# Layer 0's experts: no weights fetched ahead of the ranking, and 15 instead of 19 experts with 128 slots

**Profiler page.** How to read it: one execution, slowest core, us unless ns; L and a number is a source line. 1 busy time by engine, 2 the same in 40 slices (tenths; PEclk the granted TensorE clock), 3 DMA queues, 4 the chain that set the end, 5 groups by cost and what they waited for, 6 DMA issues and landing times.

```text
span 2450.7 us, 27437 instructions
## 1 busy us (share of the span) xinstructions
PE 2079.5 (85%) x10689; PEld 1180.2 (48%) x10689; DVE 631.0 (26%) x1491; ACT 361.1 (15%) x881; POOL 391.1 (16%) x325
## 2 busy tenths in 40 slices
PE   4998889999988998888888859888986988878885
PEld 2443444444444454444445427477854544444443
DVE  2165341111135221111112134533223111111111
ACT  1111121000001111111111122112110111111111
POOL 0000000000004222232222210000003333333232
PEclk9998898999999999998989879989998999999898
DMA  9122862122324599999999952212346999999995
GB/s 331 53 97 93 314 252 104 54 75 77 127 84 174 217 366 384 368 366 354 355 362 367 350 180 95 86 44 86 130 155 247 385 400 388 382 382 391 376 388 175
DMA packets 198716, 589.06 MB, mean 240 GB/s; under 512 B 29146, under 2 KB 36144, under 8 KB 197948
## 3 DMA queue, kind: packets, MB, share of 16 engines
q1 hardware_dynamic: 162720, 531.92, 56.8%
q0 software_dynamic: 33120, 45.16, 7.6%
q10 hardware_dynamic: 2748, 10.23, 1.1%
HBM read 580.54 MB, written 46.07 MB: 256 GB/s over the span
## 4 chain that ended last, share of the span: by engine, by line
PE 50%; DMA 29%; SPq 8%; DVE 7%; issue 4%; POOL 1%; ACT 1%; POOLq 0%; ACTq 0%; DVEq 0%
DMA ring<-in_moe_w 13%; DMA f_rows<-A 13%; PE bank L999 11%; PE bank L726 8%; SPq L543 6%; PE bank L1117 4%; PE bank L1122 3%; PE bank L1030 3%; PE bank L1003 3%; PE bank L656 2%; SPq L545 2%; PE bank L1145 2%; DMA ring<-in_w_mod 2%; PE bank L975 1%; PE bank L978 1%
## 5 line engine op out<-in xcount | busy, mean ns | idle before, releaser
L1122 PE MATMUL bank<-ring,B 128*64 128x256 f32 x2784 | 373.8, 429 | 116.3 <-DMA ring<-in_moe_w 115.4
L1122 PEld LDWEIGHTS bank<-ring,B 128*64 128x64 f32 x2784 | 217.7, 155 | 252.9 <-DMA ring<-in_moe_w 130.5
L2278 POOL DMA_INDIRECT f_rows<-A x128 | 202.8, 1584 | 795.8 <-DMA f_rows<-A 449.5
L999 PE MATMUL bank<-hT,ring 128*128 128x512 f32 (+1 forms) x768 | 285.5, 525 | 1.1 <-ACT Y L2120 1.1
L1821 DVE TENSOR_TENSOR B<-bank,B 128x128 f32<-128x128 f32 (+1 forms) x128 | 39.8, 311 | 776.1 <-ACT B L2176 776.1
L726 PE MATMUL bank<-hT,ring 128*128 128x512 f32 (+1 forms) x608 | 221.8, 519 | 2.3 <-DVE hT L1306 2.3
L999 PEld LDWEIGHTS bank<-hT,ring 128*128 128x128 f32 x768 | 146.8, 192 | 131.1 <-issue 122.9
L1145 PE MATMUL bank<-ring,B 128*64 128x256 f32 x1392 | 169.3, 386 | 0.0
L726 PEld LDWEIGHTS bank<-hT,ring 128*128 128x128 f32 x608 | 115.4, 192 | 103.1 <-issue 95.1
L2272 POOL DMA_INDIRECT B<-h_rows,A x128 | 134.6, 1052 | 60.5 <-issue 38.2
L2176 ACT ACTIVATE B<-bank 128x128 f32<-128x128 f32 (+1 forms) x128 | 37.5, 293 | 713.7 <-PE bank L1122 561.1
(11 more groups left out here) (326 smaller groups left out, 2067.7 us busy)
## 6 DMA issues: line engine op xcount, KB each, us to landing
ring<-in_moe_w SPq DMA_DIRECT2D x306, 1024.0 KB
hT<-in_moe_w SPq DMA_DIRECT2D x52, 1024.0 KB
ring<-in_w_mod SPq DMA_DIRECT2D x16, 3072.0 KB
ring<-in_w_gate SPq DMA_DIRECT2D x16, 2048.0 KB
Y<-in_moe_w SPq DMA_DIRECT2D x26, 1024.0 KB
ring<-in_w_in SPq DMA_DIRECT2D x4, 3072.0 KB
ring<-in_w_branch SPq DMA_DIRECT2D x16, 512.0 KB
ring<-in_w_out SPq DMA_DIRECT2D x4, 2048.0 KB
```

What stands on the lines that cost most here:

```text
L999: last = mm(bank[c % 2][:, 0:size], wg[:, k, c * P:(c + 1) * P], hT[:, k, 0:size], start=(k == 0), stop=(k == KD - 1))
L1122: last = mm(bank[2][64 * j:64 * j + 64, 0:256].rearrange("p (i f) -> p i f", i=2), xT[:, at:at + 64], w13[:, :, k, j * P:(j + 1) * P], sta ...
L2278: pool.indirect_dma_start(out=rows_of(f_rows[acc], layer, form), out_offset=bass.IndirectOffsetOnAxis(ap=rows, axis=0), in_=ysb[:, slot, 0 ...
```

**Starting point.**

| | before |
|---|---|
| median of 3 runs | 2454.09 us |
| the profiled execution's own time, and its span | 2452.49, 2450.7 us |
| TensorE busy (matmuls), mean granted clock | 2079.5 us (85%), 0.931 |
| VectorE, ScalarE, GpSimd busy | 631.0, 361.1, 391.1 us |
| HBM read | 580.54 MB |
| chain that ended last | PE 50%, DMA 29%, SyncE's queue 8%, VectorE 7% |
| layer 0's experts: first hidden matmul, last output matmul | 805.3 us, 1424.95 us |
| in 900 to 1000 us: TensorE busy, DMA share, GB/s | 83.75 us, 1.03, 382 |
| in 1100 to 1200 us: the same | 82.79 us, 1.00, 353 |
| in 1400 to 1410 us, and 1410 to 1420 us: DMA share | 0.61, 0.22 |

**Computes.**

```python
scores = sigmoid(h @ w_router)                      # 64 experts
_, idx = top_k(scores + b_router, 6)                # 6 experts for each token
wts = s_sel / sum(s_sel) * 2.5
for e in range(64):                                 # toks: the tokens that chose e
    a = silu(h[toks] @ w1[e]) * (h[toks] @ w3[e])   # w1, w3: 1024 x 256
    acc[toks] += (a @ w2[e]) * wr                   # w2: 256 x 1024
out = acc + (silu(h @ ws1) * (h @ ws3)) @ ws2       # the shared expert
```

**Patch.**

```diff
-BIGS = (19, 0)
-EARLY = 4
+BIGS = (15, 0)
+EARLY = 0
```

**Effect.** Run time stayed within half a per cent, down by 0.29%.

The kernel after the change takes 2444.12 us (median of 13 runs, 2438.51 to 2452.52) against 2453.45 us of the kernel before on the same chips: ratio 0.9971, 95% interval 0.9957 to 0.9985. That is 7.1 us (1 - 0.9971 times 2453), between 3.7 and 10.5 us. The forecast was 2443 us, 11 us less than before; a gain of 11 lies just outside this interval. One of the six runs of the kernel after with a full expert put back near its end took 3480.51 us at a granted clock of 0.554 and is left out of its ratio.

What follows compares the result with a forecast made beforehand. The prediction took layer 0's expert stage to be bound by weight loads, with TensorE mattering only at its ends. Late fetch +3, sooner slot release -6 and tail -8 gave -11, so 2454 becomes 2443 us, range 2429 to 2462.

Steps and rivals of the forecast that it cites:

- The stage is bound by the loads, and TensorE's work matters only at its ends: Layer 0's expert stage: three 1 MB weight loads per expert bound it; less TensorE work counts only at start and tail.
- The fetch itself is hidden, and the lost early fetch costs 3 us through the table of rows: Stage start: four experts' weights land by about 796, before matmuls at 805; contention with the row table's scatter and read-back costs 3 us.
- Slots released sooner give 6 us: Stage head, 828.9 to about 870 us: small experts free slots sooner, recovering about 0.15 x 41 = 6 us of transfer time.
- A small expert in the place of a full one at the end gives 8 us: Stage tail: last four experts all small instead of one full and three small; shorter hidden and output matmuls save 8 us.
- The forecast's way to the slower side: Row table: 24 small scatters alternate with 8 KB weight packets, delaying table some 25 us; about 2465 us; chance of slower 0.13.
- The chance of a further pass through all experts: Layer 0's experts: a sixteenth expert with over 64 tokens sets off a further pass, costing hundreds of us; chance 3 in 100.

**Why the prediction was near, and where two of its terms were off.**

The main cause of the measured 7.1 us (2453.45 to 2444.12 us by the medians, ratio 0.9971) is the head of layer 0's expert stage. The kernel loads an expert's weights when a slot is released. In the kernel before, the first five experts are full ones, slots come free every 11 us, and the transfers stand idle (a share of 0.02 from 820 to 830 us) or short of loads until about 870 us; from then on both kernels move 367 GB/s at a share of 1.01. With one full expert at the head instead of five, the releases after the first come 6 to 10 us apart and the transfers are full from 830 us on. The kernel after with its first four experts' weights fetched ahead again gained 11.3 us (ratio 0.9954); the late fetch takes about 4 of them. With experts 0 to 3 computed with 64 slots on the kernel before and nothing else changed, the time fell by 18.9 us (ratio 0.9923).

- **The stage is bound by the loads, and TensorE's work matters only at its ends.** Right for the head, wrong for the tail. Making four experts small took some 10 to 22 us of busy time from TensorE in the six traces that have it, but the place decides: all four at the head gave 18.9 us, and the last full expert moved forward out of the last four gave nothing.
- **The fetch itself is hidden, and the lost early fetch costs 3 us through the table of rows.** The mechanism was right; the 3 us were charged without a working, so that their size came out is in part luck. The three loads left at 763 to 768 us and were there when the first expert began. GpSimd's wait for its scatters grew from 1.44 to 4.44 us, and the first hidden matmul starts 3.3 us later after the ranking than with the weights fetched ahead (47.1 and 43.8 us). Timed, putting the early fetch back gained 4.2 us (0.9954 against 0.9971, overlapping intervals), and 5.2 us with four small experts at the head, on one chip (2432.18 against 2437.42 us, again with overlapping intervals). So the term was 3 where 3 to 5 were measured.
- **Slots released sooner give 6 us.** The mechanism was right, the size too small. The kernel after with its first four experts' numbers written in as constants, so that only head, tail and count differ from before, gained 11.3 us (7.4 to 15.0), and 7.8 us in its trace. The term had taken the shortfall of the transfers from 829 to 870 us (0.15 of 41 us; their share over the whole stretch was 0.86) and held the first release fixed. But the first expert's output matmuls stand behind the second expert's hidden ones, 3.67 us instead of 7.11 when that is small: at the same start, that alone is 3.4 us for the first release (2.0 us were seen, 64.8 after the ranking for 66.8, as that execution's first hidden matmuls took 10.13 us for 8.75; the kernel after itself, which starts later, had 66.1). And 820 to 830 us, with a share of 0.02, was idle time that any earlier release turns into loads.
- **A small expert in the place of a full one at the end gives 8 us.** Wrong: it gives nothing. The step took the last full expert's extra matmul time as if all weights had landed, and of its 9.97 us about 3 were a clock of 0.71, not work (such a group takes 7.03 us at full clock). With the last full expert moved two positions forward on the kernel before, the time was 1.0005 of it (0.9994 to 1.0015); with the full expert put back near the end of the kernel after, the time was 0.995, not above that kernel's 0.9971. The weights of the last experts land while the full one is computed; in the kernel after the last four experts' hidden matmuls each wait for their own, the first for 3.80 us and the last for 1.67 us. The time saved on TensorE became a wait.
- **The sum.** Forecast: 3 - 6 - 8 = -11. Measured: 4 of fetch, about -11 of head, 0 of tail, which is -7. The total was near by luck: the head, set too low, and the tail, set too high, nearly made up for each other. The 4 and the 11 are both taken from the one kernel with the early fetch put back, so they add up by construction; by the traces the whole change is worth 9.7 us and that kernel 7.8, so each part is known to some 4 us only. The change itself was also overstated, 11 us forecast against 3.7 to 10.5; its ratio lies within half a per cent of before, a case that the forecast held for about as likely (0.43) as a larger gain (0.44).
- **What the change left on the table.** It keeps one full expert at the very first position. With its four extra small experts moved from the end to the head and nothing else altered, the kernel gained another 6.9 us (0.9943; the intervals just overlap) and 6.8 us in its trace: the first slot is released 57.9 us after the ranking instead of 66.1. The same move with the first four experts fetched ahead gained 8.1 us (0.9921 against 0.9954, intervals apart).

The forecast's way to the slower side had the 24 scatters take turns with weight packets of 8 KB and the table 25 us late. Neither is there. In the kernel after, from 762 to 797 us, the queue of weights and then that of the scatters moved:

```profile
q1 hardware_dynamic: 3259, 12.58, 93.1%
q0 software_dynamic: 768, 0.03, 1.7%
```

That is 12.58 MB in 3259 packets, 3.9 KB each, and 768 packets for 24 scatters of 128 rows, four rows to a packet on average. The Trainium skill's page "DMA: Bandwidth & Descriptors", in the section on queues, rings and completion order, says that each engine takes turns between the queues packet by packet, a packet holding some 9 to 17 descriptors as a rule. Counted in rows, the scatters' packets here are smaller than that. The delay of 3.0 us fits turns taken by packets of several rows; what else bears on its size no run here shows.

The traces before and after show a gain that comes and goes on the way. The ninth load's w1 is issued at 850.66 us against 862.47, 11.8 us earlier; the sixteenth's at 914.42 against 918.39, 4.0; the last at 1383.80 against 1391.78, 8.0. Part of the first number is probably a queue and not a gain: the transfers are full by then, so a load issued sooner need not land sooner. Another part is token rows. The queue of gathers and additions carries, from 800 to 930 us, in the kernel before and then in the kernel after:

```profile
q0 software_dynamic: 3161, 6.00, 17.3%
```

```profile
q0 software_dynamic: 3096, 7.23, 21.3%
```

That is 4.0% of 130 us, 5.2 us of all engines, paid early and not paid again later: the first four experts hold 301 tokens after (126, 61, 57 and 57, by the reference's routing on this input) and 111 before (16, 39, 31 and 25). The two kernels with a small head and an early fetch hold different experts there (the four fullest of the 64-slot form, or experts 0 to 3) and take the same time, 0.9921 and 0.9923, which fits; the point was not tried by itself. Not explained is the difference between the kernel after and the same with its last full expert put back near the end (0.9971 and 0.995): their stages take 661.7 and 661.9 us, and their intervals overlap. The kernel after was not timed again in the sets of runs of the other kernels, so a comparison with its 0.9971 that is this small, about 5 us, is not settled.

The chance of a further pass through all experts did not come true: by the reference's routing the sixteenth fullest expert has 61 tokens of 64.

**What to carry to other kernels.**

When a stage is bound by transfers that wait for buffers, ask first how long the transfers are idle before the first buffer comes free; small items at the head, in whatever order the rest comes, shorten just that. Work taken from the engine at the end of such a stage was worth nothing here, as the last transfers landed after it could have used them. Fetching ahead of a decision can be given up cheaply if the fetch fits behind other work, but its transfers then share the engines with that work's small transfers, and their wait is the price.

**What the runs showed of the hardware.**

Two things that the forecast did not have. The small scatters of the table suffer little from weight loads at a share of 1.0: GpSimd issues 24 of them, most at 1.28 us each, as before, and only the last one's landing is seen 3.0 us later, in all three kernels that fetch after the ranking (waits of 4.44 to 4.47 us; 1.44 us in the five others). And some waits for weights were followed by matmuls below full clock: after 3.37 us in the kernel before, the granted clock of 1390 to 1400 was 0.71, between its two levels of 1.2 and 2.4 GHz, and 16 hidden matmuls took 9.97 us instead of 7.03; with the last full expert moved forward, a wait of 3.18 us was followed by 6.65 us instead of 3.67. The Trainium skill's page "TensorE: Matmul & The Clock Gate", in its part on the clock gate, names the same two levels and ties them to how busy the engine was; the rows agree, as the low clocks follow waits.

The length of the one wait just before does not decide it. Two groups of the kernel after:

```profile
1014.96 3.67 PE L1122 MATMUL bank<-ring,B 128*64 128x256 f32 x32 [3.42 <-DMA ring<-in_moe_w]
...
1194.05 8.83 PE L1117 MATMUL bank<-ring,B 128*128 128x512 f32 x16 [1.82 <-DMA ring<-in_moe_w]
```

Behind 3.42 us the matmuls ran at full clock, and behind 1.82 us they took 8.83 us instead of 7.03; 10 us earlier there had been another wait, of 2.25 us. So a wait on the engine can cost more than its length, by 1.5 to 3 us in these rows, and it need not.
